# Recurrence gates as three one-pass products in chunks 2 to 4 of a two-layer decoder step

### What does this kernel compute?

```python
def _block_diag(x, w, b):
    xb = x.reshape(x.shape[:-1] + (N_LRU_BLOCKS, LRU_BLOCK))
    return jnp.einsum('...nc,ncd->...nd', xb, w).reshape(x.shape) + b

def _rg_lru(xc, h0, wr, br, wi, bi, lam):
    r = jax.nn.sigmoid(_block_diag(xc, wr, br))
    i = jax.nn.sigmoid(_block_diag(xc, wi, bi))
    log_a = -LRU_C * r * jax.nn.softplus(-lam)
    a = jnp.exp(log_a)
    b = jnp.sqrt(-jnp.expm1(2.0 * log_a)) * (i * xc)
    ...                                   # h[t] = a[t] * h[t-1] + b[t]

def _mixer_a(u, h0, conv_prev, w_in, cw, cb, wr, br, wi, bi, lam, w_out):
    xg = u @ w_in
    xb, gate = xg[..., :D_RNN], xg[..., D_RNN:]
    xc, conv_new = _causal_conv(xb, conv_prev, cw, cb)
    h, h_last = _rg_lru(xc, h0, wr, br, wi, bi, lam)
    y = (h * jax.nn.silu(gate)) @ w_out
    return y, h_last, conv_new
```

### What does the change do?

From chunk 2 on, the gate products of a tile are made of three one-pass products each, as the projections are. ScalarE rounds the convolution's output into `conv_hi`, in its list one block ahead of the products; GpSimd subtracts to get the remainder `conv_lo`; TensorE waits for the remainder. The gates' weights are parted once, in chunk 1's last stage. The new tiles lie over `square`, `w_stage` and the weights themselves.

```diff
+GATES_SPLIT = SAMPLES + 1
...
+        WRI_HI = sb_at("w_ri_hi", [2 * KT, 128], F32R, ws_at)
+        WRI_LO = sb_at("w_ri_lo", [2 * KT, 128], F32R, ri_at)
...
@@ GpSimd @@
                     kind, m = ORDER[c - 1] if c else ("-", 0)
+                    if g >= GATES_SPLIT and c in RI_BEFORE:
+                        n = RI_BEFORE[c]
+                        pool.wait_ge(xc_hi.sem, xc_hi.at(g, n + 1))
+                        nc.gpsimd.tensor_tensor(XL[n % 2][:], XC[:, n % 2, 0:prompt_of(g)], XH[n % 2][:].bitcast(F32),
+                                                ALU.subtract).then_inc(xc_lo.sem, 1)
+                    if kind == "z" and g + 1 == GATES_SPLIT and 1 <= m <= 2:
+                        part = slice(KT * (m - 1), KT * m)
+                        pool.wait_ge(ri_hi.sem, m)
+                        nc.gpsimd.tensor_tensor(WRI_LO[:, part, :], WRI[:, part, :], WRI_HI[:, part, :].bitcast(F32),
+                                                ALU.subtract).then_inc(ri_lo.sem, 1)
...
@@ ScalarE @@
                     if c in RI_BEFORE:
                         gates(g, RI_BEFORE[c])
                     if c in RECUR_AT:
                         decay_root(g, RECUR_AT[c])
                     if c and ORDER[c - 1][0] == "G":
                         y_high(g, "y0", ORDER[c - 1][1], Bhi)
+                    if g >= GATES_SPLIT and c + 1 in RI_BEFORE:
+                        n = RI_BEFORE[c + 1]
+                        act.wait_ge(xc_done.sem, xc_done.at(g, n + 1))
+                        nc.scalar.activation(XH[n % 2][:], XC[:, n % 2, 0:tp], ACT.Copy).then_inc(xc_hi.sem, 1)
+                    if kind == "z" and g + 1 == GATES_SPLIT and 1 <= m <= 2:
+                        part = slice(KT * (m - 1), KT * m)
+                        nc.scalar.activation(WRI_HI[:, part, :], WRI[:, part, :], ACT.Copy).then_inc(ri_hi.sem, 1)
                     if kind == "G":
                         gate_tanh(g, c, "y0")
...
@@ TensorE, gate_products @@
+                if g >= GATES_SPLIT:
+                    if n == 0 and g == GATES_SPLIT:
+                        pe.wait_ge(ri_lo.sem, 2)
+                    pe.wait_ge(xc_lo.sem, xc_lo.at(g, n + 1))
                 for w in range(2):
-                    ins = nc.tensor.matmul(PSUM[:, 4 + 2 * (n % 2) + w, 0:fl], WRI[:, w * KT + n, :],
-                                           XC[:, n % 2, 0:fl], start=True, stop=True)
+                    out, wn = PSUM[:, 4 + 2 * (n % 2) + w, 0:fl], w * KT + n
+                    if g < GATES_SPLIT:
+                        ins = nc.tensor.matmul(out, WRI[:, wn, :], XC[:, n % 2, 0:fl], start=True, stop=True)
+                        continue
+                    for k, (wr, xc) in enumerate(((WRI_HI, XH), (WRI_HI, XL), (WRI_LO, XH))):
+                        ins = nc.tensor.matmul(out, wr[:, wn, :], xc[n % 2][:], start=(k == 0), stop=(k == 2))
                 ins.then_inc(ri_done.sem, 1)
```

More of the change, by code:

```diff
@@ L274, in build @@
         assert 8 * NSEQ * SW <= place[0] - ws_at
+        ri_at = place[0]
         WRI = sb("w_ri", [2 * KT, 128])
+        WRI_HI = sb_at("w_ri_hi", [2 * KT, 128], F32R, ws_at)
+        WRI_LO = sb_at("w_ri_lo", [2 * KT, 128], F32R, ri_at)
+        assert 1024 * KT <= 4 * STAGE * KT * 128
         Khi = sb("k_hi", [2, BLK + T0], F32R)
@@ L311, in build @@
         assert 64 * BLK <= place[0] - sq_at
+        XH, XL = [], []
+        for i in range(2):
+            XH.append(sb_at(f"conv_hi{i}", [prompt_of(GATES_SPLIT)], F32R, sq_at + 8 * i * prompt_of(GATES_SPLIT)))
+            XL.append(sb_at(f"conv_lo{i}", [prompt_of(GATES_SPLIT)], F32R, sq_at + (8 * i + 4) * prompt_of(GATES_SPLIT)))
+        assert 16 * prompt_of(GATES_SPLIT) <= 12 * T0
         DIST = sb("dist", [3, BLK])
@@ L433, in build @@
         xc_done = stage("xc_done", KT)
+        split_in = [int(g >= GATES_SPLIT) for g in range(CHUNKS)]
+        xc_hi = stage("xc_hi_done", [KT * f for f in split_in])
+        xc_lo = stage("xc_lo_done", [KT * f for f in split_in])
+        ri_hi, ri_lo = stage("w_ri_hi_done"), stage("w_ri_lo_done")
         ri_done = stage("ri_done", KT)
```

### What does the profiler show before the change?

The page is one execution under the profiler, slowest core; times in us unless marked ns, Lnnn a source line. Parts: engine busy times, 40 slices in busy tenths (PEclk is TensorE's granted clock), DMA queues, the critical chain, the costliest instruction groups (busy, mean ns, idle before and its releaser), DMA issues.

```text
span 1928.8 us, 27516 instructions
## 1 busy us (share of the span) xinstructions
PE 1879.0 (97%) x10558; PEld 1716.4 (89%) x10558; DVE 1070.6 (56%) x1889; ACT 894.0 (46%) x1771; POOL 656.8 (34%) x604
## 2 busy tenths in 40 slices
PE   7989999999999999999999999999999999999997
PEld 5767887787989998899999989999998999999897
DVE  7975426645883426457843554693346459443734
ACT  6764435545663224346632353573225347432632
POOL 0136666767122123521211252222125222212531
PEclk9999999999999999999999999999999999999999
DMA  6667885478675764466767537776763676677355
GB/s 236 237 237 279 303 297 197 135 281 275 253 275 208 261 240 155 165 230 252 271 235 280 206 126 267 267 271 235 279 227 114 241 276 243 256 270 249 129 210 183
DMA packets 110481, 451.01 MB, mean 234 GB/s; under 512 B 14836, under 2 KB 55060, under 8 KB 66324
## 3 DMA queue, kind: packets, MB, share of 16 engines
q1 hardware_dynamic: 110352, 449.25, 64.5%
HBM read 362.69 MB, written 86.52 MB: 233 GB/s over the span
## 4 chain that ended last, share of the span: by engine, by line
PE 72%; DVE 13%; ACT 8%; issue 3%; DMA 2%; POOL 2%; DVEq 0%; SPq 0%; POOLq 0%; ACTq 0%
PE psum L1412 65%; ACT scores L875 2%; DVE conv_out L1085 2%; PE psum L1512 2%; PE psum L1480 1%; DMA w_stage<-w_big 1%; DVE gate_tanh L1137 1%; PE psum L1451 1%; DVE inv_rms L1054 1%; DVE lru_or_o L1118 1%; PE psum L1494 1%; DVE resid L1154 1%; DVE gate_i L1102 1%; DVE gate_half L1127 1%; PE psum L1424 1%
## 5 line engine op out<-in xcount | busy, mean ns | idle before, releaser
L1412 PE MATMUL psum<-b_hi,w_split 128*128 128x384 f32 (+2 forms) x2880 | 801.3, 353 | 8.8 <-POOL w_split L646 2.7
L1412 PE MATMUL psum<-a_hi,w_split 128*128 128x384 f32 (+2 forms) x2560 | 722.2, 356 | 9.0 <-DVE a_lo L1048 5.7
L1412 PEld LDWEIGHTS psum<-b_hi,w_split 128*128 128x128 f32 x2880 | 531.2, 188 | 41.1 <-POOL b_lo L676 4.2
L1412 PEld LDWEIGHTS psum<-a_hi,w_split 128*128 128x128 f32 x2560 | 472.0, 188 | 42.0 <-issue 8.8
L1412 PE MATMUL psum<-b_lo,w_split 128*128 128x384 f32 (+2 forms) x1440 | 503.1, 349 | 0.0
L1412 PE MATMUL psum<-a_lo,w_split 128*128 128x384 f32 (+2 forms) x1280 | 447.5, 350 | 0.0
L655 POOL TENSOR_TENSOR square_sum<-square_sum,square 128x384 f32<-128x384 f32 (+2 forms) x139 | 155.2, 1116 | 420.0 <-ACT square L811 420.0
L1412 PEld LDWEIGHTS psum<-b_lo,w_split 128*128 128x128 f32 x1440 | 271.6, 189 | 12.0 <-issue 0.4
L1412 PEld LDWEIGHTS psum<-a_lo,w_split 128*128 128x128 f32 x1280 | 241.4, 189 | 17.8 <-issue 4.2
L665 POOL TENSOR_TENSOR gate_tanh<-gate_tanh,lru_or_o 128x384 f32<-128x384 f32 (+1 forms) x80 | 88.7, 1113 | 327.6 <-DVE gate_tanh L1137 327.1
L811 ACT ACTIVATE square<-resid 128x384 f32<-128x384 f32 (+2 forms) x140 | 77.4, 553 | 257.2 <-DVE resid L1323 167.1
(11 more groups left out here) (176 smaller groups left out, 2374.4 us busy)
## 6 DMA issues: line engine op xcount, KB each, us to landing
w_split<-w_cache SPq DMA_DIRECT2D x272, 1024.0 KB, 4.8
w_cache<-w_split SPq DMA_DIRECT2D x68, 1024.0 KB, 6.7
w_stage<-w_big SPq DMA_DIRECT2D x68, 512.0 KB, 5.3
w_split<-w_cache_small SPq DMA_DIRECT2D x64, 256.0 KB, 4.4
x_stage<-x SPq DMA_DIRECT2D x32, 192.0 KB, 5.6
resid<-x SPq DMA_DIRECT2D x4, 1536.0 KB, 9.9
y_out<-resid SPq DMA_DIRECT2D x3, 1536.0 KB, 10.4
w_cache_small<-w_split SPq DMA_DIRECT2D x16, 256.0 KB, 6.3
```

What stands on the lines that cost most here:

```text
L1412: ins = nc.tensor.matmul(bank(g, c), W[:, s, w, k, :], x[:, k, 0:tt], start=(k == 0 and n == 0), stop=(k == nk - 1 and n == 2))
```

### What were the times without the change?

| what | us |
|---|---|
| median of 3 runs | 1931.52 |
| the profiled execution | 1930.97 |
| its span | 1928.8 |
| TensorE busy (10,558 matmuls) | 1879.0, 97% |
| VectorE busy | 1070.6, 56% |
| ScalarE busy | 894.0, 46% |
| GpSimd busy | 656.8, 34% |

### Did it help?

The kernel now needs 2.4% more time.

The changed kernel took 1979.62 us (median of 4 runs, 1974.26 to 1983.77), against 1932.72 us of the kernel before beside it: a ratio of 1.0239, 95% interval 1.0218 to 1.0260, so 46 us slower by the ratio (46.9 by the two medians). The forecast was 1960 us. The profiled execution took 1983.77 us, its span was 1981.7.

What follows compares the result with a forecast made beforehand. TensorE, busy for 97% of the span, was taken to set the pace. Waits of 12.6 us a chunk less eight times 0.25 gave 10.6, three chunks 32, taken as 29: 1960 us, range 1945 to 1970.

Steps and rivals of the forecast that it cites:

- 0.85 us for tile 0: Tile 0 of each chunk: convolution ends 0.9 us before its pair, the new chain takes 1.75, so 0.85 us lost.
- 4.7 for tile 1: Tile 1's products, behind tile 0's root, rounding and remainder, start near 897.4 against TensorE's arrival at 892.7: 4.7 us lost.
- 2.8 for tile 7: Tile 7, the last of each chunk: 2.8 us lost by its gate products' later start.
- 12.6 for a chunk: All eight tiles' losses in a chunk: 12.6 us together, before taking off eight times 0.25 us of gain.
- tile 2, forecast at 0.4: Tile 2's gate products in each chunk: 0.4 us lost.
- tiles 3 to 6, forecast at 3.9: Later starts delay the next projection and convolution; the loop settles at about 10.5 us a tile against 9.6 to 10.1: 3.9 us.
- the end of the sum: Per chunk 12.6 us less eight times 0.25 gives 10.6; three chunks 32, taken as 29 for waits given back behind gates.
- The products' gain: On TensorE, six one-pass products take 1.04 us against about 1.30 for a pair: 0.25 us freed, 6 us over 24 pairs.
- the wait of 0.37 us at tile 5: In the kernel before, the sixth pair already waited 0.37 us for the convolution, starting 0.06 us after its end.
- The added work itself: ScalarE's rounding, about 0.53 us, and GpSimd's subtraction, 1.11 us, follow the convolution; priced through the waits they cause.
- the weights' parting in chunk 1: Parting the gates' weights in chunk 1 was to fall into idle time of ScalarE and GpSimd.
- The rival that lost: Follow-up rival: the loss lies in the products, the weights' parting or the added work, expecting 1950 us or more; no chance given.

### Why was the forecast right in its direction and more than a third short in its size?

**The main cause.** Each tile's gate products wait for a remainder that comes out of two engines' lists, and TensorE, the engine that sets the end, idles for 37.5 us ahead of them (0.6 us with the float32 products). The idling also halves TensorE's clock behind tile 1 and tile 7 of each chunk: spare products in those two waits, which bring nothing forward, took the changed kernel from 1979.62 to 1966.72 us. Without the waits most of the loss is gone: one-pass products that wait for a remainder at tile 0 of each chunk alone took 1932.47 us, and rounding and remainders that TensorE does not wait for 1938.45.

**The waits were forecast well.** Forecast were 0.85 us for tile 0, 4.7 for tile 1, 2.8 for tile 7 and 12.6 for a chunk; measured were 0.71, 4.79, 2.68 and 12.5 (37.5 over three). Read from the order of ScalarE's list and the durations of rows, the chain of tile 0's square root, tile 1's rounding and its remainder came out within 0.2 us. In between it was less exact: tile 2, forecast at 0.4, did not wait, and tiles 3 to 6, forecast at 3.9, waited 4.1 to 4.8, so the agreement of the chunk's sum is in part luck.

**The step that failed** is the end of the sum: three chunks of 10.6 us, 32, of which 3 us were taken off because a wait might be given back later. Nothing was given back, and a term was missing: what the clock loses behind a wait was put at nothing, without a reason. The sum priced 4.7 us of idling at 4.7 us; behind it TensorE ran at a granted clock of 0.50 from 904.75 to 910 us. From the rows, 2.8 us are lost behind tile 1 and 1.7 behind tile 7, an estimate of 13.5 us in three chunks; filling both waits gave 10 to 13 us back, tile 1's alone 7 to 10, depending on how the scatter of the runs is taken out. With 36.9 us of added waits, 13.5 of clock and 24 times 0.24 us of gain the sum is 44.6 us (41.4 if the 3.2 us that the float32 products' weight loads waited before are counted), against 46 measured. The profiled pair differs by 53 us of span, but 7.8 of these stand ahead of chunk 2's first gate products (896.59 against 888.75 us), of which only 0.7 are a new wait. Four other kernels that are the same as the changed one up to there, parting included, came to this place between 890.0 and 890.6 us, so most of the 7.8 is the scatter of executions; from there to the end the pair differs by 45.1 us.

**The products' gain** was forecast at 0.25 us a pair and is 0.24 where TensorE sets the pace. It was never worth 6 us of the whole: with the one-pass products made from the parts of tile 0 alone, the kernel took 1932.47 us, a ratio of 1.0009 to the kernel before. From tile 3 to tile 5 VectorE works without a gap in the kernel before, and earlier products there wait for its convolution (0.79 us at tile 4); cutting VectorE's final products short made the kernel before 4.3 us faster. The forecast saw the wait of 0.37 us at tile 5 but did not conclude that the gain ends there.

**The added work itself** was taken as free but for the chain. Alone, with no one waiting for it, it cost a ratio of 1.0043, about 8 us; with the rounding alone 1.0017. GpSimd's subtraction stretched a pair of VectorE's final products from 1.15 to 1.98 us, and two roundings in ScalarE's list made VectorE wait 0.8 us longer. How much of this is inside the waits of the changed kernel was not separated. That the weights' parting in chunk 1 falls into idle time held: the kernel that took 1932.47 us has it in.

**The rival that lost.** If the products, the parting or the work were the cause, the kernels that have those alone would have been slow; they took 1932.47 and 1938.45 us. If only the place of the rounding were, moving it up would have cured it; it took 1965.17 us, because the wait went from tile 1 (0.43 us left) to tile 2 (3.25), behind a ScalarE list that is full at the start of a chunk. With TensorE's products half a block later as well, the kernel took 1948.39 us, and TensorE still waited 13.8 us. How much of the rest is VectorE's list and how much the interference was not settled.

### What carries over to other kernels?

A wait ahead of the engine that sets the end is priced at its length plus what the engine's clock loses behind it: here a wait of 4.8 us cost about 7 (from tile 0's products to tile 2's 18.0 us passed in place of 10.9). Before an operand gets a longer way of making, follow each engine's list in order: the new step inherits everything that stands ahead of it in ScalarE's list, and moving it up hands the wait to the next step in that list. A gain on one engine is worth nothing in the stretch where another one has no gap, and a helper that works beside a full VectorE can slow it.

### What was not expected of the hardware?

TensorE's granted clock fell to 0.50 behind a single wait of 4.79 us in an engine otherwise 95% busy, and behind 2.68 us at tile 7, where three waits of 1.1 to 2.0 us stood in the 32 us before; behind those of 1.98, 1.09 and 1.42 us in chunk 2 it did not. The length of the wait does not decide alone: with the rounding moved up, the clock was 0.50 from 927 to 930 us, behind a wait of 1.97 us at tile 4. A VectorE operation with two SBUF inputs, 0.61 us by itself, took up to 1.44 us beside a GpSimd subtraction; these rows show the shortest and longest of the eight final products of chunk 2 in the kernel with all the added work (ns, shortest/median/longest) and in that with the rounding alone:

```profile
L1184 DVE SCALAR_TENSOR_TENSOR resid<-resid,vec,inv_rms x8: 608/617/1442, 1264.0 to 1281.7; 128x384 f32<-128x384 f32 x8
```

```profile
L1175 DVE SCALAR_TENSOR_TENSOR resid<-resid,vec,inv_rms x8: 608/612/620, 1269.4 to 1286.3; 128x384 f32<-128x384 f32 x8
```
